# Laying out the start loads of an eight-core decoder layer so that each transfer reads one piece of memory

### Which function is being tuned?

```python
u = rms_norm(h, norm_mix_g)
proj = einsum('bsd,de->bse', u, w_in)          # gates, conv input, q, k, v
y_conv = gate_b * causal_dwconv(gate_c * hc, conv_w)
y_attn = sliding_window_attention(q, k, v, sinks, bias, d)   # window 128
y = concatenate([rms_norm(y_conv, g1), rms_norm(y_attn, g2)], axis=-1)
h = h + einsum('bse,ed->bsd', y, w_out)
u = rms_norm(h, norm_ffn_g)
up = causal_dwconv(einsum('bsd,df->bsf', u, w_up), ffn_conv_w) + ffn_conv_b
g, val = up[..., :D_FF], up[..., D_FF:]
h = h + einsum('bsf,fd->bsd', silu(g) * val, w_down)
```

### What was edited?

In memory, x of a core was one array of 128 rows by 3096 columns, so a pair's rows (520 columns, 2080 bytes; 528 for the first) lay 12,384 bytes apart. A half unit's rows (512 columns, 2048 bytes) lay 4096 bytes apart. The host now stores each pair, the halo and each half as one piece, its 128 rows one behind the other. The transfers have the same sizes, destinations, semaphores and order; only the source addresses differ. Later units are stored as before.

```diff
+            def x_rows(part):
+                return x[P * part.start:P * part.stop].rearrange("(p c) -> p c", p=P)
+
             for kind, n in START_LOADS:
                 if kind == "half":
                     u, half = divmod(n, 2)
-                    sp.dma_start(w_raw[:, u, half_columns(half)], w_main[u][:, half_columns(half)]) \
+                    source = w_main[u].rearrange("p c -> (p c)")[half * P * HALF:(half + 1) * P * HALF]
+                    sp.dma_start(w_raw[:, u, half_columns(half)], source.rearrange("(p c) -> p c", p=P)) \
                       .then_inc(w_loaded[u] if half else w_half_loaded[u], 16)
                 elif kind == "x":
                     part = slice(KD + n * X_STEP * TC if n else 0, KD + (n + 1) * X_STEP * TC)
-                    sp.dma_start(x_gains[:, part], x[:, part]).then_inc(x_loaded[n], 16)
+                    sp.dma_start(x_gains[:, part], x_rows(part)).then_inc(x_loaded[n], 16)
                 else:
                     part = slice(KD + KD * TC, KD + KD * TX)
-                    sp.dma_start(x_gains[:, part], x[:, part]).then_inc(halo_loaded, 16)
+                    sp.dma_start(x_gains[:, part], x_rows(part)).then_inc(halo_loaded, 16)
...
+    halves = w_main[:HALVED].reshape(HALVED, P, 2, HALF).transpose(0, 2, 1, 3)
+    w_main[:HALVED] = halves.reshape(HALVED, P, KD * P)
...
-        cores.append({"x": np.ascontiguousarray(own), "vectors": np.ascontiguousarray(vectors), **shared})
+        cuts = [0] + [KD + n * X_STEP * TC for n in range(1, KD // X_STEP + 1)] + [KD + KD * TX]
+        own = np.concatenate([own[:, start:end].ravel() for start, end in zip(cuts, cuts[1:])])
+        cores.append({"x": own, "vectors": np.ascontiguousarray(vectors), **shared})
```

### What does the profiler show before the change?

One profiled execution on the slowest core, in us unless ns is written; L12 is line 12 of the kernel. 1 busy time (PEld: TensorE's weight loads), 2 busy tenths in 40 slices (PEclk: granted clock), 3 DMA queues, 4 the chain that ended last, 5 costly groups with the idle time before them and its releaser, 6 DMA issues.

```text
span 306.1 us, 5986 instructions; the slowest of 8 cores (304.5 to 306.1 us)
## 1 busy us (share of the span) xinstructions
PE 301.0 (98%) x2387; PEld 291.3 (95%) x2387; DVE 238.9 (78%) x439; ACT 179.2 (59%) x318; POOL 67.3 (22%) x48
## 2 busy tenths in 40 slices
PE   8999999999999999999999999999999999999996
PEld 6988899889999999999999999999999999999996
DVE  2597979798979885999999999999999965555510
ACT  4686887584667665766656657567566453333310
POOL 1000000000000000666466466456453000000000
PEclk9999999999999999999999999999999999999999
DMA  6987765315643863556556555555555669777300
GB/s 126 271 287 240 149 208 168 109 69 161 194 137 114 234 196 103 179 203 203 178 170 197 180 175 192 168 195 184 170 188 149 175 178 282 207 204 200 96 19 17
DMA packets 17271, 52.61 MB, mean 172 GB/s; under 512 B 1843, under 2 KB 4188, under 8 KB 17244
## 3 DMA queue, kind: packets, MB, share of 16 engines
q1 hardware_dynamic: 17200, 52.18, 56.1%
q10 hardware_dynamic: 44, 0.05, 0.4%
HBM read 51.16 MB, written 1.06 MB: 171 GB/s over the span
## 4 chain that ended last, share of the span: by engine, by line
PE 90%; DVE 4%; DMA 3%; SPq 2%; issue 0%; ACT 0%
PE psum L531 28%; PE psum L533 28%; PE psum L532 28%; DMA w_raw<-w_main 3%; PE psum L671 1%; PE psum L627 1%; SPq L484 1%; PE psum L648 1%; PE psum L550 1%; DVE w_lo L428 1%; SPq L480 1%; DVE w_lo L979 0%; DVE u_lo L1023 0%; DVE scratch L1029 0%; DVE scratch L1034 0%
## 5 line engine op out<-in xcount | busy, mean ns | idle before, releaser
L531 PE MATMUL psum<-u_hi,w_hi 128*128 128x258 f32 (+2 forms) x496 | 144.8, 292 | 0.7 <-DVE u_lo L1023 0.2
L532 PE MATMUL psum<-u_lo,w_hi 128*128 128x258 f32 (+2 forms) x496 | 141.6, 285 | 0.0
L533 PE MATMUL psum<-u_hi,w_lo 128*128 128x258 f32 (+2 forms) x496 | 141.4, 285 | 0.0
L767 ACT ACTIVATE w_hi<-w_raw 128x1024 fp32r<-128x1024 f32 (+1 forms) x91 | 93.8, 1033 | 36.6 <-PE psum L533 33.3
L428 POOL TENSOR_TENSOR w_lo<-w_raw,w_hi 128x512 fp32r<-128x512 f32 x40 | 66.1, 1671 | 164.1 <-ACT w_hi L767 164.1
L428 DVE TENSOR_TENSOR w_lo<-w_raw,w_hi 128x1024 fp32r<-128x1024 f32 (+1 forms) x71 | 84.2, 1190 | 21.9 <-ACT w_hi L767 21.9
L531 PEld LDWEIGHTS psum<-u_hi,w_hi 128*128 128x128 f32 x496 | 94.0, 189 | 3.7 <-issue 1.8
L532 PEld LDWEIGHTS psum<-u_lo,w_hi 128*128 128x128 f32 x496 | 94.1, 190 | 0.3
L533 PEld LDWEIGHTS psum<-u_hi,w_lo 128*128 128x128 f32 x496 | 94.3, 190 | 0.0
L531 PE MATMUL psum<-g_hi,w_hi 128*128 128x256 f32 (+1 forms) x240 | 67.9, 283 | 0.0
L533 PE MATMUL psum<-g_hi,w_lo 128*128 128x256 f32 (+1 forms) x240 | 67.5, 281 | 0.0
(11 more groups left out here) (124 smaller groups left out, 206.6 us busy)
## 6 DMA issues: line engine op xcount, KB each, us to landing
w_raw<-w_main SPq DMA_DIRECT2D x67, 512.0 KB, 3.5
w_raw<-w_down SPq DMA_DIRECT2D x16, 448.0 KB, 4.3
w_raw<-w_down SPq DMA_DIRECT2D x8, 512.0 KB, 4.4
w_raw<-w_main SPq DMA_DIRECT2D x6, 256.0 KB, 6.0
bias<-bias_rows SPq DMA_DIRECT2D x2, 512.0 KB, 7.8
out<-h SPq DMA_DIRECT2D x8, 128.0 KB, 4.3
x_gains<-x SPq DMA_DIRECT2D x3, 260.0 KB, 7.4
x_gains<-x SPq DMA_DIRECT2D x1, 504.0 KB, 9.3
```

What stands on the lines that cost most here:

```text
L531: pe.matmul(o, hi, a_hi, start=first, stop=False)
L532: pe.matmul(o, hi, a_lo, start=False, stop=False)
L533: return pe.matmul(o, lo, a_hi, start=False, stop=last)
L767: act.activation(w_hi[:, u % SLOTS, 0:n], w_raw[:, u % RAW_SLOTS, 0:n], ACT.Copy).then_inc(w_hi_done, 1)
```

### What were the times without the change?

| | |
|---|---|
| time, median of 3 | 307.83 us |
| the profiled execution: its time, its span | 308.16 us, 306.1 us |
| spans of the 8 cores | 304.5 to 306.1 us |
| PE (TensorE) busy | 301.0 us, 98% |
| DVE (VectorE), ACT (ScalarE), POOL (GpSimd) busy | 238.9, 179.2, 67.3 us |
| mean HBM rate of the core | 171 GB/s over the span |
| granted TensorE clock | 1.000 on the slowest core |
| transfers of the first units' halves | 6, of 256 KB, median 6.0 us from issue to landing |
| transfers of x | 3 of 260 KB, 7.4 us; one of 264 KB, 5.0 us |
| transfer of the halo | 1 of 504 KB, 9.3 us |

### What was expected?

TensorE sets the end but waits in the first 20 us for split pieces and their transfers. Of at most 1.5 us, 0.5 was credited to layout and 0.4 to the path: 307.83 - 0.4 = 307.4 us, range 306.3 to 308.2.

### Did it help?

Change in run time: -0.18%.

The changed kernel takes 307.03 us (median of 15 runs) beside 307.75 us for the kernel before (15 runs of the same series). The ratio is 0.9982, 95% interval 0.9975 to 0.9989: 0.55 us less, between 0.34 and 0.77 us. Some executions of either kernel ran with a lower clock on part of the cores and took 321 us or more; the ratios, and from here on the medians too, leave them out.

What follows compares the result with a forecast made beforehand.

Steps and rivals of the forecast that it cites:

- No byte and no packet less: Start loads: the change removes no byte or transfer; 2 KB rows stay 2 KB at the destination, as many packets expected.
- The end moves as the start does: After the start nothing changes, so any gain is an earlier start of an otherwise equal stream of matmuls.
- The size: Whole kernel: 0.4 us off 307.83 us, giving 307.4 us.
- a slow stretch of 5 to 8 us: Start loads: queues busy 0.85 at only 151 GB/s; if wholly from scattered source rows, at most 1.5 us to gain.
- credited the layout with a third: Of the 1.5 us at most, 0.5 us, since the same scattered rows reached 308 GB/s just afterwards.
- Which arrival counts: Start phase: most gain through pairs of x that ScalarE awaits, less through the later half; 0.4 us in sum.
- the later half: VectorE works on the halo until 17.61 us, takes this half at 17.91; its earlier arrival alone gives 0.3 us.
- Crowding as the way to a slower end: 8 to 11 us: sixteen engines reading neighbouring addresses, 308 to 230 GB/s, 1.0 us longer, 308.8 us; slower by over 0.2%: 0.15.

Runs made afterwards that it cites:

- the third series: Changed kernel, no further edit, timed again beside the kernel before traced on the same chip: 306.92 us beside 307.65, ratio 0.9983.

### Why was the prediction right, and where it was not?

The main cause of the measured 0.55 us is that the start loads come in earlier when each reads one piece of memory. In two traced executions of the kernel before, ScalarE took the third unit's first half at 15.86 and 15.70 us on average over the cores. In three of the changed kernel it took it at 15.00, 14.87 and 14.74 us. The sum of squares of x, VectorE's last step of the start phase, followed from 22.0 us to 21.2 or 21.3, and everything after that is equal: 283 us in each. Some 0.4 of the 0.9 us are that SyncE could issue that half earlier, at 5.6 us instead of 6.0 on average; what held its issues back isn't shown. With the scatter made four times as wide instead, the kernel took 309.08 us beside 307.13.

- **No byte and no packet less: right.** The packet count is 17271 on both pages. The alignment of the rows hardly changed either, so it is an unlikely cause. The Trainium skill, "DMA: Bandwidth & Descriptors", section "How a descriptor splits into AXI transactions", says that a descriptor which doesn't start on a 256-byte boundary costs extra beats. The rows of the halves begin at multiples of 2048 bytes within their tensor in both layouts, so by that page they would gain nothing from it. The rows of the last three pairs of x lay 48 x 256 + 96 bytes apart and now lie 8 x 256 + 32 bytes apart, so in both layouts their starts go through the same eight offsets from such a boundary. No run here tests alignment by itself.
- **The end moves as the start does: right.** The chain of waits over the first 22 us ran mainly over transfers and their issue, and the span less the moment of square_sum stayed within half a microsecond over eight traced executions.
- **The size: 0.4 us forecast, 0.55 us measured, but one step under it failed.** It looked for the scattered rows' cost in a slow stretch of 5 to 8 us (151 GB/s on one core), credited the layout with a third of the 1.5 us there, 0.5 us, and came to 0.4 us for the path without a term that says how. Over the eight cores that stretch had 199 and 185 GB/s in the two traces of the kernel before and 203, 230 and 198 in the three of the changed one. The mean of 18 GB/s more is 0.06 MB, by estimate 0.2 us of loading where 0.5 was credited. The slowest part of it, 5 to 7 us, had 173 GB/s before and 163 after: the dip stays without the scatter. Behind it the rate recovers better, from 7 to 9 us at 296 GB/s after 255, and from 13 to 15 us it is 318 after 294. From 0 to 14 us the cores' mean rate was 215 and 217 GB/s in the two traces of before and 226, 233 and 224 in the three of the changed kernel. Taking 216 and 228, that is 14 us x 12 GB/s = 0.17 MB more, by estimate 0.6 us of loading at the 290 GB/s of the windows around 12 us. That the forecast came near is partly luck: most of the gain lies outside the stretch that it was drawn from.
- **Which arrival counts: wrong.** The forecast gave most of the gain to the pairs of x and 0.3 us to the later half (which it called the second unit's; it is the third's), and nothing to the halo. Measured, the last pair's last tile was rounded 0.2 to 0.6 us earlier, while the halo was taken 0.6 to 0.7 us and the half 0.7 to 1.1 us earlier. The 0.3 us rested on VectorE working on the halo until 17.61 us on one core, as if that moment were fixed. There the halo stood in VectorE's order behind the late last pair of x, and in 9 of the 16 core timelines of the kernel before VectorE waited for the halo's own transfer (in 5 of the 24 of the changed kernel), so halo and half came forward together. With only x and the halo packed, the mean span fell 0.26 us, with only the halves 0.17 +- 0.17 us, and with both 0.37 us. So the gain of x and the halo is clear of the noise; that the halves gain is likely but not shown by the times.
- **Crowding as the way to a slower end: not seen.** It put a fall to 230 GB/s from 8 to 11 us at 1.0 us more. The means of the eight cores there were 284, 290 and 281 GB/s in the changed kernel and 281 GB/s in both traces of the kernel before.
- **What the forecast left out: the time is that of the slowest of eight cores.** The changed kernel's slowest core was at 305.04, 305.06 and 305.04 us on average in its three series, with times of 307.03, 307.09 and 306.92 us. The kernel before had 305.12 us in one series and 305.66 in another, with 307.13 and 307.65 us. So the gain in time was 0.55, 0.0 and 0.5 us, although the mean core gained 0.4 to 0.5 us in both series where it can be compared. The layout takes away lateness. Where the kernel before had little of it on its slowest core, the time shows nothing. That its lateness differs between the two series is measured; why isn't, since each was on a chip of its own and at another time.

The clock adds a little. The kernel before had a mean granted clock of 0.994 or less in 9 of 208 and 15 of 184 core executions of its two series, the changed kernel in 6 of 280 over three. The one such case traced in the kernel before follows a pause of TensorE of 1.94 us in the start phase of one core, behind a late halo. Among full-clock executions alone the mean spans of the third series still differ by 0.4 to 0.5 us (304.8 and 304.3), so nearly all of the 0.48 us there stays without the clock.

What stays open is the property of memory behind it. The Trainium skill, "DMA: Bandwidth & Descriptors", section "Latency and other measured facts", reports copies whose rows lie a large power of two apart falling from 207 GB/s at 512 KiB to 103 GB/s at 4 MiB, and advises to lay tiles out contiguously; it names aliasing of memory channels as an inference. This case agrees with the advice at far smaller distances. At 16,384 and 49,536 bytes one core of each pair fell to 164 to 185 GB/s, and going from 4096 and 12,384 bytes to none gained about 5% of the rate of the first 14 us. Whether channels, or rows of the memory, or the neighbour core's stream decide it was not tried.

### What carries over to other kernels?

Store what one transfer reads as one piece, above all for the loads that a start phase waits for: it changed no packet and was worth 0.4 to 0.5 us on the mean core for 3.1 MB here. Judge such a change by the spans of all cores and in more than one series, since the time is that of the slowest and can hide or show the same gain. And look for what a late transfer holds up beyond its own users: here the halo stood ahead of the last tile of x in VectorE's order, and on one core of one traced execution of the kernel before TensorE stood still for 1.94 us, about 1.1 of them by that order, and its granted clock was then 0.50 for over 2 us.

### What did the runs show that was not expected?

The cost of scattered rows was shared unequally: with rows four times as far apart, the two cores of each pair moved 185 and 334, 183 and 355, 164 and 355, and 179 and 361 GB/s from 8 to 11 us, with all queues busy. With the changed kernel's contiguous loads the same pairs had 276 and 272, 282 and 292, 306 and 272, and 274 and 294. The sums fell by 5 to 10% only, so it is mostly the share that shifts.

One kernel's own level can differ by more than the effect of a change: 307.13 and 307.65 us for the kernel before in two series (0.5 us), where the changed kernel stayed within 0.17 us over three.

An engine that loads nothing set the start phase on some cores. Eight small matmuls for the attention bias took 2.10 us of TensorE on some cores and 1.16 us on others of the same execution of the changed kernel, at a granted clock of 1.00 in both. On four cores where they took 2.10 us, ScalarE waited for them until 8.64 us, and the last sum of the start phase began at 21.20 or 21.21 us whether the half was taken at 14.55 or at 15.03 us. On the two where they took 1.16 us it began at 20.87 and 20.61 us.
